# The layer norm's factor and offset rows of a gating unit, moved from GpSimd to VectorE

**Profile.** How to read it: one execution, slowest core, us unless ns; L and a number is a source line. 1 busy time by engine, 2 the same in 40 slices (tenths; PEclk the granted TensorE clock), 3 DMA queues, 4 the chain that set the end, 5 groups by cost and what they waited for, 6 DMA issues and landing times.

```text
span 1808.7 us, 27148 instructions; the slowest of 8 cores (1791.7 to 1808.7 us)
## 1 busy us (share of the span) xinstructions
PE 1628.0 (90%) x8310; PEld 772.8 (43%) x8310; DVE 1228.1 (68%) x3512; ACT 642.7 (36%) x827; POOL 390.8 (22%) x531
## 2 busy tenths in 40 slices
PE   2887987989998999899998689999999999999976
PEld 0333433444445656444443234444444444444432
DVE  6737667665666458546367877867777777777786
ACT  1575435544543225663363231024201430044112
POOL 1000005546500014654604420000000000000130
PEclk9898988999999999999999899999999999999988
DMA  8844232545366435275533335555545555545814
GB/s 143 155 86 85 56 65 62 123 97 104 91 118 115 92 69 133 54 125 189 93 60 63 55 64 89 83 93 85 91 82 93 83 89 86 93 83 87 152 30 186
DMA packets 47547, 171.88 MB, mean 95 GB/s; under 512 B 6128, under 2 KB 7600, under 8 KB 42160
## 3 DMA queue, kind: packets, MB, share of 16 engines
q0 software_dynamic: 28912, 125.75, 41.5%
q1 hardware_dynamic: 18496, 44.39, 8.2%
HBM read 278.25 MB, written 17.60 MB: 164 GB/s over the span
## 4 chain that ended last, share of the span: by engine, by line
PE 70%; DVE 10%; ACT 7%; issue 6%; POOL 3%; DMA 2%; SPq 0%; DVEq 0%; ACTq 0%; POOLq 0%
PE PA L1021 20%; PE PB L1021 19%; PE PA L722 13%; PE PA L917 4%; ACT arena L1128 3%; PE PA L728 3%; PE PA L758 3%; DVE arena L1495 2%; DVE arena L1365 1%; PE PA L891 1%; POOL arena L527 1%; DMA arena<-w_hist 1%; PE PB L917 1%; POOL arena L529 1%; PE PB L924 1%
## 5 line engine op out<-in xcount | busy, mean ns | idle before, releaser
L1021 PE MATMUL PA<-arena 128*128 128x512 bf16 x1792 | 401.3, 383 | 23.1 <-DVE arena L1827 11.0
L722 PE MATMUL PA<-arena 128*128 128x512 bf16 x1728 | 401.3, 391 | 7.8 <-ACT arena L1142 7.8
L1021 PE MATMUL PB<-arena 128*128 128x512 bf16 x1664 | 372.4, 384 | 16.7 <-DVE arena L1827 16.0
L1021 PEld LDWEIGHTS PA<-arena 128*128 128x128 bf16 x1792 | 176.6, 99 | 241.1 <-issue 36.1
L1530 DVE SCALAR_TENSOR_TENSOR arena<-PB,arena 128x128 bf16<-128x128 f32 x896 | 193.6, 286 | 99.6 <-PE PB L651 99.6
L722 PEld LDWEIGHTS PA<-arena 128*128 128x128 bf16 x1728 | 169.8, 100 | 210.2 <-issue 31.3
L1021 PEld LDWEIGHTS PB<-arena 128*128 128x128 bf16 x1664 | 164.1, 99 | 219.1 <-issue 27.7
L1852 DVE TENSOR_TENSOR arena<-arena,PA 128x512 f32<-128x512 f32 x184 | 119.0, 682 | 40.6 <-PE PA L1021 29.3
L1495 DVE TENSOR_TENSOR arena<-arena 128x2048 bf16<-128x2048 bf16 (+1 forms) x108 | 86.0, 796 | 85.7 <-ACT arena L1128 76.6
L1128 ACT ACTIVATE arena<-arena 128x4096 bf16<-128x4096 bf16 x32 | 115.4, 3609 | 37.3 <-DMA arena<-xp 37.3
L758 PE MATMUL PA<-arena 128*128 128x512 bf16 x512 | 118.3, 385 | 4.1 <-DVE arena L1552 4.1
(11 more groups left out here) (249 smaller groups left out, 2070.2 us busy)
## 6 DMA issues: line engine op xcount, KB each, us to landing
arena<-slabs POOLq DMA_DIRECT2D x146, 512.0 KB, 5.2
arena<-xp POOLq DMA_DIRECT2D x32, 1024.0 KB, 9.6
arena<-w_uv POOLq DMA_DIRECT2D x4, 2048.0 KB, 16.5
arena<-xT SPq DMA_DIRECT2D x16, 512.0 KB, 13.9
yT<-arena SPq DMA_DIRECT2D x32, 256.0 KB, 2.2
tab<-arena SPq DMA_DIRECT2D x8, 768.0 KB, 8.0
arena<-tab SPq DMA_DIRECT2D x8, 768.0 KB, 4.4
arena<-w_hist POOLq DMA_DIRECT2D x4, 1024.0 KB, 25.7
```

Of the source, the lines that this page charges most:

```text
L722: i = e.matmul(bank[2 * (k % 2) + h], lhsT=xr[n % 4][:, 2048 * cc + 128 * kk:2048 * cc + 128 * kk + 128], rhs=Wssm[:, kk, 512 * h:512 * h ...
L1021: o = e.matmul(bank_of(u, m), lhsT=w_[:, i, :], rhs=X[:, i, :], start=(first and i == 0), stop=(i == 7), skip_group_check=not first)
```

**Starting point.**

| what | value |
|---|---|
| time, median of 3 runs | 1810.19 us (1807.79 to 1811.97) |
| profiled execution, its own time | 1810.29 us |
| its span, slowest core (all: 1791.7 to 1808.7) | 1808.7 us |
| PE busy | 1628.0 us (90%) |
| DVE busy | 1228.1 us (68%) |
| ACT busy | 642.7 us (36%) |
| POOL busy | 390.8 us (22%) |
| PE busy within 740 to 800 us | 51.8 us of 60 |
| DVE busy within 740 to 800 us | 28.4 us of 60 |
| POOL busy within 740 to 800 us | 47.3 us of 60 |

**Task.**

```python
def sgu_mixer(z, ln_g, ln_b, w_s, b_s):
    u, v = jnp.split(jax.nn.gelu(z), 2, axis=-1)
    v = layernorm(v, ln_g, ln_b)          # (v - mean) * rstd * ln_g + ln_b over 1024 channels
    v = v.reshape(bsz, seq // 128, 128, 8, 128)
    w = jnp.where(causal[None], w_s, 0)
    mixed = jnp.einsum('hts,bcshd->bcthd', w, v) + b_s.T[:, :, None]
    return u * mixed.reshape(bsz, seq, 1024)

# per layer
z = rmsnorm(x, g) @ w_in                  # 1024 channels for s5, 1024 for u, 1024 for v
y_ssm = s5_mixer(...)                     # state recurrence, gelu, then y * sigmoid(y @ glu_w + glu_b)
y_sgu = sgu_mixer(...)
x = x + concat(rmsnorm(y_ssm), rmsnorm(y_sgu)) @ w_out
x = x + square(relu(rmsnorm(x) @ w_up)) @ w_down
```

**Modification.** GpSimd no longer applies the two rows. VectorE applies them, one block (two operations, with a wait for the loaded rows ahead) at the end of each of eight rounds of the joint stage. The GLU loads stand directly behind the loads of the rows, of the mixing weights and of the mask in GpSimd's order, instead of behind the fourth block.

```diff
@@ GpSimd
             e.dma_start(out=A(44, 1024), in_=sguw_d[:, :]).then_inc(s_wm, 16)
             e.dma_start(out=smask, in_=smask_d[:, :]).then_inc(s_wm, 16)
-            e.wait_ge(s_ln, 32)
-            for c in range(8):
-                e.wait_ge(s_zn, c + 1)
-                e.tensor_tensor(out=zv[:, c, :], in0=zv[:, c, :], in1=lnrows[:, 0, :], op=ALU.mult).then_inc(s_zp, 1)
-                e.wait_ge(s_zp, 2 * c + 1)
-                e.tensor_tensor(out=zv[:, c, :], in0=zv[:, c, :], in1=lnrows[:, 1, :], op=ALU.add).then_inc(s_zp, 1)
-                if c == 3:
-                    e.wait_ge(s_uv, 24)
-                    for m in range(8):
-                        e.dma_start(out=glu[m], in_=glu_d[m]...).then_inc(s_glw, 16)
+            e.wait_ge(s_uv, 24)
+            for m in range(8):
+                e.dma_start(out=glu[m], in_=glu_d[m]...).then_inc(s_glw, 16)
@@ VectorE
+            LN_AT = (20, 21, 24, 25, 27, 28, 29, 30)
             for n in range(32):
                 if 13 <= n <= 28:
                     tq(n - 13)
...
+                if n in LN_AT:
+                    c = LN_AT.index(n)
+                    e.wait_ge(s_ln, 32)
+                    e.wait_ge(s_zn, c + 1)
+                    e.tensor_tensor(out=zv[:, c, :], in0=zv[:, c, :], in1=lnrows[:, 0, :], op=ALU.mult).then_inc(s_zp, 1)
+                    e.wait_ge(s_zp, 2 * c + 1)
+                    e.tensor_tensor(out=zv[:, c, :], in0=zv[:, c, :], in1=lnrows[:, 1, :], op=ALU.add).then_inc(s_zp, 1)
                 if n == 26:
                     e.wait_ge(s_wm, 32)
```

**After the run.** Slower: a run takes 0.97% more time than it did.

| | before | after |
|---|---|---|
| time, median of 4 runs | 1810.84 us | 1827.97 us |
| range | 1807.79 to 1811.97 | 1826.43 to 1829.26 |
| ratio to before, 95% interval | 1 | 1.0097 [1.0079, 1.0114] |
| profiled span, slowest core | 1808.7 us | 1824.9 us |
| PE busy | 1628.0 us | 1622.4 us |

The changed kernel is 17.1 us (0.97%) slower. Some executions of the experiments' kernels, and of the kernel before on their chip, had one die at a lower granted clock and took up to 2052 us instead of some 1811; all ratios leave such executions out. GpSimd lost 36 us of busy time, and VectorE, which took over 16 operations, is busy 6.5 us less than before.

What follows compares the result with a forecast made beforehand. TensorE and VectorE were taken to bound the joint stage together, and TensorE from there to the end. The sum 24.5 - 2 - 5.0 - 1.2 = 16.3 us slower gave 1826 us, range 1818 to 1833 us.

Steps and rivals of the forecast that it cites:

- TensorE and VectorE set the pace of the joint stage together: Joint stage: both engines set the pace, as each round's yst waits for VectorE's tq; no time of its own.
- the rows land near 748.7 us: Joint stage: with VectorE silent GpSimd's chain runs about 2 us quicker, so the rows land then, against 750.78 us before.
- round 21's `tq` is 24.5 us late: Joint stage: the first pair, ahead of this tq, waits for the rows and ends near 750.2 us; 24.5 us lost.
- TensorE can run group 22 ahead: Joint stage, during the stall: TensorE runs this group, then stands; about 2 us come back once the rounds resume.
- 1 to 3 us for the clock: After the stall: a lower granted clock could add 1 to 3 us; not in the sum.
- TensorE's 5.0 us of waits for VectorE's products go: Joint stage: without GpSimd's 16 operations, which slowed VectorE's two products, TensorE's waits for them vanish; 5.0 us gained.
- the wait of 1.2 us for the last block goes: TensorE's wait for the last block vanishes with GpSimd's operations moved; 1.2 us gained.
- nothing behind the stage can absorb the rest: Behind the joint stage: TensorE is the bound to the end, so the remaining delay stays in full.
- the earlier issue of the output weights and of the GLU loads meets no wait of note: Loads of output weights and GLU: issued earlier, they cause no wait of note; no time in the sum.

**Why the prediction was right.**

The forecast was 1826 us, with 1818 to 1833; measured were 1827.97 us. The main cause of the outcome: VectorE applies the first pair (the two operations that apply the rows to one block) in round 20 and there waits 26.0 us for two rows whose load GpSimd issues only behind its last chain; all later VectorE work, which needs no rows, stands behind it, and TensorE is idle for 22.1 us. With the pairs moved to rounds 25 to 31, the rest of the change kept, the kernel took 0.9958 of the time before [0.9936, 0.9979]; with the pairs left and only the row loads issued one chain earlier, 0.9963 [0.9948, 0.9979]. Either edit takes the loss away and leaves a gain.

The mechanism was the forecast one. That the number is so close is in part luck: the lower clock behind the stall cost 2.7 us that the sum left out, and on core 7 the other terms together came out 3.3 us more favourable than forecast.

These are rows of TensorE, core 7, in the kernel before:

```profile
730.09 0.83 PE L841 MATMUL PB<-arena 128*128 128x128 bf16 x12 [0.94 <-ACT arena L1219]
...
740.53 4.99 PE L758 MATMUL PA<-arena 128*128 128x512 bf16 x16 [4.15 <-DVE arena L1552]
...
769.66 0.83 PE L841 MATMUL PB<-arena 128*128 128x128 bf16 x12 [2.43 <-DVE arena L1658]
...
771.72 4.78 PE L758 MATMUL PA<-arena 128*128 128x512 bf16 x16
...
786.29 3.61 PE L891 MATMUL PA<-arena 128*128 128x512 bf16 x16 [1.77 <-ACT arena L1238]
```

The last of them is the first GLU matmul; in the kernel after it is

```profile
807.82 2.53 PE L884 MATMUL PA<-arena 128*128 128x512 bf16 x11 [1.74 <-ACT arena L1231]
```

Step by step, on core 7, with times from the first matmul of the joint stage (622.00 us before, 626.46 us after). `tq` are the three VectorE operations of a round that make the operand of TensorE's next `yst`, the first of the short products behind a group; group 22 is the 16 matmuls of round 22:

- Forecast: TensorE and VectorE set the pace of the joint stage together. Not so away from GpSimd's operations. With the pairs moved to rounds 25 to 31, TensorE waited for a `tq` once between 680 and 850 us, for 0.4 us, and in the kernel after, from group 24 (768.88 us) to the last group, not at all, while VectorE waited 1.55 to 6.54 us for TensorE ahead of each `tq`. No term of the sum hung on it; it is also why the pairs found room.
- Forecast: the rows land near 748.7 us, and round 21's `tq` is 24.5 us late. Right, and 0.8 us too much. With VectorE silent the last chain took 11.6 us instead of 13.1 (from its first copy to the issue of the load), and the first operation on the rows started 6.2 us after that issue instead of 7.5; why the loads landed sooner stays open. That `tq` came 23.7 us later (753.83 after, 725.66 before, each less its start).
- Forecast: TensorE can run group 22 ahead, and that gives back about 2 us. Right as it stands, but it was lost again. The next `yst` came 21.2 us later (755.74 after, 730.09 before), 2.5 less than the `tq`. From there to the start of group 24 the kernel after took 13.1 us and before 10.4, 2.7 more. After the stall the granted clock stood at 0.50: group 23 took 4.99 us instead of 3.62, and from that `yst` to the group 2.9 us passed instead of 1.6. So group 24 started 23.9 us later, where the sum had 22.5. The forecast had named 1 to 3 us for the clock and left them out of the sum; that is the size that was off.
- Forecast: TensorE's 5.0 us of waits for VectorE's products go. The mechanism was right, and so was the size in the median of the cores: from the start of group 24 to the first GLU matmul it was 44.0 us before and 39.0 after. On core 7 it was too small: 45.76 us before and 38.94 us after, 6.8 us less. The waits in that stretch add up to 4.6 us; besides, before, one group there took 4.78 us instead of 3.62 and the short products ahead of it some 0.6 us more, in the stretch from 770 to 780 us, where the granted clock stood at 0.83 behind a wait of 2.43 us. That makes 6.4 of the 6.8 us: such waits can cost the lower clock behind them too. Only core 4 has the same (a wait of 2.43 us, a group of 4.91 us, 45.8 us for the stretch); on the other six cores the longest of these waits was 1.5 to 1.8 us, no group behind one was slow, and the stretch took 43.3 to 44.3 us.
- Forecast: the wait of 1.2 us for the last block goes. Right, GLU and mixing took 1.4 us less on core 7 and 1.7 us less in the median of the cores.
- Forecast: nothing behind the stage can absorb the rest. Right as far as the trace can tell, the time from there to the last product was 933.65 us before and 933.45 after in the median of the cores, with 9 us between the cores before and 15 after.
- Forecast: the earlier issue of the output weights and of the GLU loads meets no wait of note. Right for the GLU loads. The kernel before with the GLU loads alone moved took 0.9999 of the time [0.9983, 1.0016]. The loads of the output weights were not issued earlier in the stage: GpSimd waited 34.69 us for TensorE (L841) ahead of them and issued the first at 803.17 us, 176.7 us into the stage, where before it was 168.8 us (790.84). No instruction waited for them between 800 and 900 us.

By these steps the sum is +23.9 - 6.8 - 1.4 = 15.7 us for this core, and by the medians of the 8 cores 18.75 - 1.7 - 0.2 = 16.85 us, with 17.1 measured. With the cores so far apart behind the stage, that these agree to 0.3 us is chance.

The wait is not additive with what else runs. With the wait alone added to the kernel before (nothing moved, GpSimd still applying the rows) the kernel took 1.0214 of the time [1.0172, 1.0256]: the stall of 24.0 us of TensorE shifted GpSimd's operations onto VectorE's scaling of the weights of group 24, and TensorE waited 17.8 us for that, where it waited 4.1 us before.

Why VectorE's products were slow beside GpSimd: before, the two products with both inputs in SBUF (L1658) took up to 4.18 us instead of 0.76 (the prediction read 3.82) while GpSimd's operations of 2.1 us ran, and the addition of the same `tq`, whose one input lies in PSUM (L1655), kept its 0.69 us. The Trainium skill (SBUF — State Buffer, Who interferes with whom) states it so: an instruction of VectorE with two SBUF inputs contends with a GpSimd instruction that reads SBUF, one with at most one SBUF input does not (outside its 2-port modes), and the one that comes second is blocked until the other ends. The traces agree on both kinds.

**What to carry to other kernels.**

An operation moved to another engine takes its waits along. Before it is put between that engine's other work, ask when its latest input arrives, here a load behind a chain on a third engine, and compare that with the time at which the engine reaches the place; five rounds later the same work was a gain of 0.4%. Work taken off GpSimd can cost VectorE nothing: the pair of 1.4 us fitted into each round, and VectorE's busy time fell, as its products no longer ran beside GpSimd.

**What was not expected of the hardware.**

GpSimd's operations slow VectorE's operations with one large input about as much as those with two. With the wait alone added, four normalizations (128x1024 bf16, L1707) took 8.86 us instead of 1.92, and eight scalings (128x512 bf16, L1552) 11.47 us instead of 2.18, where two products with two inputs had gone from 0.76 to 4.18 us. GpSimd's own 128x1024 operations took 2.11 to 2.31 us there, against 2.12 or 2.13 with VectorE idle (kernel before, from 777.82 us): VectorE bore nearly all of it. Eight scalings that ran beside GpSimd's issues of the eight GLU loads (767.38 us, 4.31 us) took 4.25 us instead of 2.18, so issuing loads went with a slowdown too. The Trainium skill (SBUF — State Buffer, Who interferes with whom) names `tensor_scalar` among the operations that can run in a 2-port mode and then contend with GpSimd; the slowdown agrees, though no trace here shows the mode.
